# Moving the spatial gate's statistics, root and norm beside the values' product, in a two-block transformer kernel

**Profile.** How to read it: one execution, slowest core, us unless ns; L and a number is a source line. 1 busy time by engine, 2 the same in 40 slices (tenths; PEclk the granted TensorE clock), 3 DMA queues, 4 the chain that set the end, 5 groups by cost and what they waited for, 6 DMA issues and landing times. The chain is left out here.

```text
span 4275.2 us, 38140 instructions
## 1 busy us (share of the span) xinstructions
PE 3967.6 (93%) x14044; PEld 2233.5 (52%) x14044; DVE 1190.3 (28%) x2043; ACT 911.6 (21%) x1910; POOL 405.3 (9%) x585
## 2 busy tenths in 40 slices
PE   7978999999999998999989999999999979999994
PEld 3435765554585645465444854656544654444442
DVE  1014433330050303024330412655430241111115
ACT  1105311110031112021110322633420221111111
POOL 0005100000000000000000002300000102222224
PEclk9999999999999999999999999989999979999996
DMA  6510111114411011342222213810112119999996
GB/s 248 203 60 11 37 59 54 49 49 159 166 50 59 33 37 51 123 171 74 74 66 72 79 49 131 352 69 35 45 60 77 60 62 390 390 396 396 390 401 233
DMA packets 142537, 589.80 MB, mean 138 GB/s; under 512 B 19953, under 2 KB 26097, under 8 KB 114769
## 3 DMA queue, kind: packets, MB, share of 16 engines
q1 hardware_dynamic: 107040, 478.02, 30.0%
q0 software_dynamic: 35232, 109.60, 6.7%
q10 hardware_dynamic: 144, 0.52, 0.0%
HBM read 529.34 MB, written 82.84 MB: 143 GB/s over the span
## 5 line engine op out<-in xcount | busy, mean ns | idle before, releaser
L1084 PE MATMUL ps<-arena 128*128 128x512 f32 (+1 forms) x1920 | 688.0, 521 | 1.6 <-POOLq L3513 1.6
L1084 PEld LDWEIGHTS ps<-arena 128*128 128x128 f32 x1920 | 364.6, 190 | 324.5 <-issue 308.1
L806 PE MATMUL ps<-arena 128*128 128x256 f32 x2088 | 461.3, 382 | 14.7 <-ACT arena L836 10.5
L806 PEld LDWEIGHTS ps<-arena 128*128 128x128 f32 x2088 | 398.3, 191 | 75.1 <-issue 11.2
L3143 PE MATMUL ps<-arena 128*64 128x512 f32 (+1 forms) x1152 | 388.5, 605 | 31.3 <-DMA arena<-w_gate_up 29.4
L636 PE MATMUL ps<-arena 128*128 128x512 f32 (+1 forms) x1072 | 376.9, 509 | 13.9 <-DVEq L3513 7.4
L1032 PE MATMUL ps<-arena 128*128 128x512 f32 x768 | 333.8, 597 | 10.6 <-DVEq L3513 9.4
L636 PEld LDWEIGHTS ps<-arena 128*128 128x128 f32 x1072 | 202.1, 191 | 194.7 <-issue 160.0
L529 PE MATMUL ps<-arena 128*128 128x512 f32 (+1 forms) x648 | 276.2, 587 | 17.3 <-DVEq L3513 10.1
L3143 PEld LDWEIGHTS ps<-arena 128*64 128x64 f32 (+1 forms) x1152 | 149.3, 166 | 233.4 <-issue 230.9
L1917 PE MATMUL ps<-arena 128*128 128x512 f32 x576 | 250.7, 597 | 9.5 <-POOLq L3513 7.2
(11 more groups left out here) (377 smaller groups left out, 3871.7 us busy)
## 6 DMA issues: line engine op xcount, KB each, us to landing
arena<-w_gate_up SPq DMA_DIRECT2D x144, 1024.0 KB, 10.8
arena<-ada SPq DMA_DIRECT2D x144, 512.0 KB, 4.7
arena<-w_down SPq DMA_DIRECT2D x72, 1024.0 KB, 13.3
y_rows<-arena POOLq DMA_DIRECT2D x12, 4096.0 KB, 68.0
arena<-ffn_in SPq DMA_DIRECT2D x88, 512.0 KB, 3.2
arena<-ffn_out SPq DMA_DIRECT2D x32, 512.0 KB, 3.6
arena<-ret_qk SPq DMA_DIRECT2D x16, 512.0 KB, 3.3
arena<-ret_v SPq DMA_DIRECT2D x16, 512.0 KB, 3.2
```

What stands on the lines that cost most here:

```text
L806: mm = pe.matmul(k.ps[:, n % 4, 0:w], lhsT=k.ring[:, u % SLOTS, (c % 8) * P:(c % 8 + 1) * P], rhs=x[:, c, o:o + w], start=c == 0, stop=c = ...
L1084: mm = pe.matmul(k.ps[:, 2 * s + j % 2, 0:w], lhsT=k.ring[:, u % SLOTS, c * P:(c + 1) * P], rhs=k.H[:, c, o:o + w], start=c == 0, stop=c = ...
```

**Timings so far.**

| | before |
|---|---|
| time, median of 3 runs | 4287.15 us (4285.28 to 4294.86) |
| the profiled execution's own time | 4277.08 us |
| its span | 4275.2 us |
| mean granted TensorE clock | 0.966 of full |
| busy TensorE matmul | 3967.6 us (93%) |
| busy VectorE | 1190.3 us (28%) |
| busy ScalarE | 911.6 us (21%) |
| busy GpSimd | 405.3 us (9%) |

**Computes.**

```python
q, k, v, u, g = jnp.split(h_lat @ w_in, splits, axis=-1)
s_lat = spatial_gating(jax.nn.gelu(u), jax.nn.gelu(g), w_s, b_s)      # the context tokens likewise
a_lat = neighbourhood_attention(heads(q), heads(k), heads(v), heads(kc), heads(vc), rpb)
y_lat = jnp.concatenate([a_lat, s_lat], axis=-1) @ w_out

def spatial_gating(u, v, w_s, b_s):
    mu = jnp.mean(v, axis=-1, keepdims=True)
    var = jnp.mean(jnp.square(v - mu), axis=-1, keepdims=True)
    vn = (v - mu) * lax.rsqrt(var + EPS)
    vc = vn.reshape(B, N // 128, 128, 8, 64)
    mixed = jnp.einsum('gpq,bnqgc->bnpgc', w_s, vc) + b_s.T[None, None, :, :, None]
    return u * mixed.reshape(B, N, SGU_WIDTH)
```

**Patch.** The gate's stage is split in two classes. `GateNorm` holds the transfers of weights and bias, the statistics, the root and the norm, and runs as the `beside` of the values' product, whose VectorE, ScalarE and GpSimd parts call it first. `SpatialGate` keeps the mixing. The two token products change places, since the norm needs g; the scratch memory moves behind the blocked tokens that the values' product reads. GpSimd waits for its two transfers before the stage's end, in place of TensorE and VectorE in the gate's stage.

```diff
 class SpatialGate(Stage):
-    def __init__(self, k, dram, G, U, off):
-        self.k, self.dram, self.G, self.U = k, dram, G, U
+    def __init__(self, k, norm, G, U):
+        self.k, self.norm, self.G, self.U = k, norm, G, U
+        self.mix = k.sig("mixed_ready").take(NTT)
+        self.used = k.sig("mixed_taken").take(NTT)
+
+    def vector(self, dve):
+        k, norm = self.k, self.norm
+        for t in range(NTT):
+            dve.wait_ge(k.sig("mixed_ready").sem, self.mix + t + 1)
...
+    def tensor(self, pe):
+        k, norm = self.k, self.norm
+        for t in range(NTT):
+            if t >= 4:
+                pe.wait_ge(k.sig("mixed_taken").sem, self.used + t - 3)
...
+class GateNorm(Stage):
+    def __init__(self, k, dram, G, off):
...
     def gpsimd(self, pool):
         k = self.k
         pool.dma_start(self.ws, self.dram["sgu_w"]).then_inc(k.sig("stage_data").sem, 16)
         pool.dma_start(self.bs, self.dram["sgu_b"]).then_inc(k.sig("stage_data").sem, 16)
+        pool.wait_ge(k.sig("stage_data").sem, self.data + 32)
...
             dve.tensor_scalar(G[:, t, :], G[:, t, :], self.mv[:, t, 0:1], self.sd[:, t:t + 1],
-                              ALU.subtract, ALU.mult).then_inc(k.sig("gate_normed").sem, 1)
-        dve.wait_ge(k.sig("stage_data").sem, self.data + 32)
-        for t in range(NTT):
-            dve.wait_ge(k.sig("mixed_ready").sem, self.mix + t + 1)
...
+                              ALU.subtract, ALU.mult)
...
-    def tensor(self, pe):
-        k = self.k
-        pe.wait_ge(k.sig("stage_data").sem, self.data + 32)
-        for t in range(NTT):
-            pe.wait_ge(k.sig("gate_normed").sem, self.vn + t + 1)
-            if t >= 4:
-                pe.wait_ge(k.sig("mixed_taken").sem, self.used + t - 3)
...
-    add(TokLinear(k, d["hyb_vg"], 1, V, lat=HB))
     add(TokLinear(k, d["hyb_vg"], 1, G, func=ACT.Gelu_apprx_tanh, t0=4))
-    add(SpatialGate(k, d, G, U, F + 15360))
+    norm = GateNorm(k, d, G, F + 20480)
+    add(TokLinear(k, d["hyb_vg"], 1, V, lat=HB, beside=norm))
+    add(SpatialGate(k, norm, G, U))
     add(Neighbourhood(k, d, QK, V, F + 15360, F + 23040))
```

More of the change, by code:

```diff
@@ L1157 @@
 class SpatialGate(Stage):
-    def __init__(self, k, dram, G, U, off):
-        self.k, self.dram, self.G, self.U = k, dram, G, U
+    def __init__(self, k, norm, G, U):
[6 more added lines that the diff above has]
+            dve.wait_ge(k.sig("mixed_ready").sem, self.mix + t + 1)
+            a = dve.tensor_tensor(norm.tmp[:, t % 2], k.ps[:, t % 4, :].rearrange("p (a b) -> p a b", a=4),
+                                  norm.bs, ALU.add)
+            a.then_inc(k.sig("mixed_taken").sem, 1)
+            dve.wait_ge(k.sig("mixed_taken").sem, self.used + t + 1)
+            dve.tensor_tensor(k.H[:, 4:8, t * P:(t + 1) * P], norm.tmp[:, t % 2],
+                              self.U[:, 0:4, t * P:(t + 1) * P], ALU.mult)
+    def tensor(self, pe):
[3 more added lines that the diff above has]
+                pe.wait_ge(k.sig("mixed_taken").sem, self.used + t - 3)
+            for g in range(8):
+                half = (g % 2) * 64
+                mm = pe.matmul(k.ps[half:half + 64, t % 4, (g // 2) * P:(g // 2 + 1) * P],
+                               lhsT=self.G[:, t, g * 64:(g + 1) * 64], rhs=norm.ws[:, g, :], start=True, stop=True)
+            mm.then_inc(k.sig("mixed_ready").sem, 1)
+class GateNorm(Stage):
+    def __init__(self, k, dram, G, off):
+        self.k, self.dram, self.G = k, dram, G
         self.ws, self.bs = k.at(off, 8, P), k.at(off + 1024, 4, P)
@@ L1170, in __init__ @@
         self.root = k.sig("root_ready").take(1)
-        self.vn = k.sig("gate_normed").take(NTT)
-        self.mix = k.sig("mixed_ready").take(NTT)
-        self.used = k.sig("mixed_taken").take(NTT)
     def gpsimd(self, pool):
```

**Effect.** The edit hardly moved the run time (-0.31%).

| | before | after |
|---|---|---|
| time, median of 10 runs each, on the same chips | 4285.71 us | 4271.07 us (4268.04 to 4281.15) |
| ratio, with its 95% interval | | 0.9969 (0.9959 to 0.9979) |
| the profiled execution's own time | 4277.08 us | 4281.15 us |
| its span | 4275.2 us | 4279.3 us |
| mean granted TensorE clock | 0.966 | 0.965 |

The kernel is faster by 0.31%, that is 13.3 us of 4285.7 (9.0 to 17.6). One of the ten runs before took 15175.24 us; the ratio is taken over fast runs alone and leaves it out. What a trace shows reliably is the length of a stage.

A forecast was written before the change was run, and what follows sets the result against it. The prediction took TensorE to bound the token products and the bias transfer to bound the gate's stage first. Removing 9.4 us of wait and 1.2 us of mixing, 10.6 us, turned 4287.15 into 4276.5 us, range 4269 to 4284.

The forecast's parts named there:

- The wait ahead of the mixing: Gate's stage, last eviction's end to first mixing matmul: moving transfers, statistics, root and norm beside the values' product removes 9.4 us.
- That both chains filled the same 9.4 us: Gate's stage: the bias transfer released the first matmul; statistics, root and first normalised tile fit into the same 9.4 us.
- That the moved work delays no eviction in the values' product: Values' product: ScalarE is held some 6 us, a tile takes 6.9 us and four banks are free, so no late eviction.
- The mixing: Gate's stage after the wait: at full clock VectorE sets the pace, about 1.4 + 8.2 = 9.6 us instead of 10.8.
- the TensorE part: Mixing at full clock: eight matmuls take 0.66 us, so a tile of sixteen takes 1.3 us.
- That the shorter mixing is the clock's: Mixing: behind a busy product the clock should still be full, where it started at 0.50; another 1.2 us gained.
- The side case of the forecast: Mixing stays at the low clock: only 8.4 us are gained, and the kernel takes 4278.8 us.
- Attention neither gains nor loses: Attention stage: it begins with its own bias transfers and an idle TensorE, as before, so its length should not change.
- What was feared: Attention stage: the clock comes back some 20 us later, adding about 10 us; kernel ends at 4287 or a little above.
- The predicted time: Whole kernel: 9.4 + 1.2 = 10.6 us gained, so 4287.15 becomes about 4276.5 us.

**Why the prediction was right.**

The main cause of the measured 0.31%: the gate's stage fell from 20.36 to 9.45 us, because two chains stood side by side ahead of its first matmul, the transfers of its weights and bias and the statistics with root and norm, and both went beside the values' product, some 41 us bound by TensorE. That took 9.4 us of waiting out of the stage, and the mixing behind it, now at the full clock, took 1.5 us less. Together it is 10.9 us; the measured gain is 13.3 us with an interval of 9.0 to 17.6, which holds it.

- **The wait ahead of the mixing, forecast 9.4 us, measured 9.4.** TensorE started 9.45 us after the last eviction before and 0.09 us after it now.
- **That both chains filled the same 9.4 us.** This was the step on which a shorter change would have failed. With the transfers alone moved, the first matmul waited for the norm, 6.8 us, and the stage lost 3.1 us (ratio 1.0001). With the norm alone moved, it waited for the transfer, 9.1 us, and the stage was 0.4 us shorter (ratio 1.0001), which is no gain that can be told from scatter: with the two products' order alone changed, and the gate's code left as it was, the stage was 0.6 us shorter. The parts add to 3.5 us, both together give 10.9: chains that run side by side pay only once the last is gone.
- **That the moved work delays no eviction in the values' product, forecast and found.** An eviction is ScalarE's copy of a finished tile out of PSUM. The root was done 5.8 us after VectorE's first statistic, and ScalarE then waited 1.4 us more for the product's first tile. The two products took 84.3 us before and after.
- **The mixing, forecast to fall from 10.8 to 9.6 us by the full clock, measured 9.3.** The direction and the pace of VectorE were right: twelve operations of 0.69 us, the pairs 1.33 us apart. Mis-sized was the TensorE part. The forecast took eight records in 0.66 us as a rate and came to 1.3 us a tile of sixteen; the tile took 5.46 / 6 = 0.91 us, so VectorE's first addition came after 1.2 us and not 1.4. VectorE's own part took 8.1 us where 8.2 was forecast. A row's length is not its count times a rate. In the attention stage of the changed kernel eight such records take 0.66 us (at 335.54) and twelve 0.88 (at 325.92), so one more costs 0.055 us, and some 0.22 us stands once in each row.
- **That the shorter mixing is the clock's, forecast 1.2 us, measured 1.5.** With the transfers back in the stage, the same mixing behind an idle TensorE began at a granted clock of 0.50 and took 10.8 us. The side case of the forecast, a gain of 8.4 us with the mixing at the low clock, has no sum behind it: without the wait and with a mixing of 10.8 us as before the gain would be 9.4. No run here had the short wait together with the low clock throughout.
- **Attention neither gains nor loses.** In the first pair of traces it lost 3.2 us, in two falls of the clock. Falls of this kind came in traces with and without the change; attention lay between 105.7 and 107.5 us in the four traces whose gate stage kept a wait (the kernel before, and those with the transfers, the norm or the products' order alone changed), and at 108.9 and 106.0 in the two without one (the changed kernel, and the one with the transfers a stage earlier still). What was feared, a clock that comes back some 20 us later and costs 10 us, did not come: it came back 21.7 us into attention before and 21.3 after. Nothing shows that the change had a share in the 3.2 us.
- **The predicted time, 4276.5 us, against 4271.07.** Of the difference of 5.4 us, 1.4 lie in the starting value (4287.15 from three runs, 4285.71 from ten), 0.3 in the stage, and 1.3 between the difference of the medians (14.6) and that of the ratio (13.3). The other 2.4 us stand between the 13.3 of the runs and the 10.9 of the traces. A second kernel with the same short stage, the two transfers moved one stage earlier still, had a ratio of 0.9970 (0.9959 to 0.9981). The order of the products alone had 0.9996 (0.9986 to 1.0005), which neither shows nor excludes these 2.4 us. They are open, and smaller than the intervals' half width of 4.3 us.

Where the trace of one execution is set against another, the whole span misleads here: it was 4.1 us longer after, while the stage was 10.9 us shorter. The 15 us between them are spread over stages that nobody changed, 2.2 us ahead of the products, 3.2 in attention, 2.8 up to the experts, 3.6 in them and 3.2 behind. Behind attention the kernel took 3860.3 us before and 3869.9 after, and 3860.6 in the second kernel with the short gate stage.

**What to carry to other kernels.**

A wait is put down to what came last; before it is priced, look for a second chain that ends shortly ahead of it, for the move of one alone is worth only the distance between the two. If small work of idle engines and its transfers can both go beside a stage that TensorE bounds, count in addition the clock that TensorE keeps across the seam. Read the cost of one more matmul from the difference of two rows of unlike count, and not from one row divided by its count. In a kernel of several milliseconds, judge a change of 10 us by its stage in the trace and by ten runs for the whole, never by two spans.

**What the runs showed of the hardware.**

In the kernel before, TensorE stood idle from 288.9 us on. The granted clock was 1.00 in the window up to 293 and 0.54 in the one up to 298, and the mixing that followed ran at 0.50 from 298.3 to 302.

```profile
289.00:293.00 4.00, 0.00 (x0) 0.00 (x0) 3.97 (x11) 0.00 (x0) 1.31 (x2) 1.00 0.84 296
293.00:298.00 5.00, 0.00 (x0) 0.00 (x0) 3.17 (x10) 1.49 (x2) 0.00 (x0) 0.54 0.87 340
```

The Trainium skill, TensorE: Matmul & The Clock Gate, section "HAM oscillation — how this bites in real kernels", describes a kernel that waits for transfers between short bursts of matmuls and falls back to the lower clock each time. The trace agrees for this wait of 9.4 us.

Not expected was a fall without such a wait. This is TensorE's timeline of the kernel after ahead of its fall at about 342 us:

```profile
337.09 1.45 PE L1344 MATMUL ps<-arena 64*128 64x256 f32 x8
338.47 0.44 PE L1386 MATMUL ps<-arena 128*64 128x128 f32 x4
340.33 0.63 PE L1371 MATMUL ps<-arena 128*128 128x128 f32 x4 [1.42 <-issue]
340.89 0.44 PE L1386 MATMUL ps<-arena 128*64 128x128 f32 x4
341.64 0.66 PE L1371 MATMUL ps<-arena 128*128 128x128 f32 x4 [0.31 <-ACT arena L1468]
342.22 1.20 PE L1344 MATMUL ps<-arena 64*128 64x256 f32 x4
```

The longest idle time is 1.42 us, and the last row already takes 1.20 us for four records, where eight of the kind took 1.45 at 337.09. The kernel before has the same idle times of 1.4 and 0.3 us at this work and kept 1.00. The pair stands three times in the trace of each of the six kernels (before, after and the four of the experiments). Six of these 18 times the clock fell, within 1 us behind the second idle time and for 3 to 7 us; twelve times it kept 1.00, and nowhere else behind the stage's first low stretch did it fall. Attention with two such falls took 3.2 us longer than attention with none, and this scatter stood beside the change measured here.
